# q and k transposed by DMA instead of TensorE, and three accumulators for the projections, in a layer of banded and dilated attention

## What was changed

The transposes are taken from TensorE. SyncE's queue issues them as DMA transposes from `qkb` to `kT` and `qT`, placed two pieces behind the tile's last P; QK keeps its place and waits for them. `qkb` grows, so that two tiles of the B groups fit (A still has one place). The PSUM bank is a third accumulator of the projections. The identity goes. In the output part sixteen semaphores are merged into two, which frees them.

```diff
     def take_acc():
-        b = count["acc"] % 2
+        b = count["acc"] % 3
@@ make_plan
         for j0 in [None] + (list(range(0, g["nqc"], 4)) if t["full"] else []):
-            st = put(i, 4, op="T", t=t, j0=j0, use=count["tr"])
-            count["tr"] += 1
+            st = put(t["p"][-1]["i"] + 2, 8.5, op="T", t=t, j0=j0)
             t["tr"].append(st)
             i += gap
+        tt[t["n"] % 2] += len(t["tr"])
+        t["tT"] = tt[t["n"] % 2]
@@ buffers
-        qkb = sb("qkb", [128, 1152], BF16, nxt())
+        qkb = sb("qkb", [128, 1536], BF16, nxt())
-            p_nd0, p_nd1, acc0, acc1, p_tr, p_cu = (...)
+            p_nd0, p_nd1, acc0, acc1, acc2, p_cu = (...)
-        p_acc, p_nd = [acc0, acc1], [p_nd0, p_nd1]
+        p_acc, p_nd = [acc0, acc1, acc2], [p_nd0, p_nd1]
@@ pe_attention
-                elif op == "T":
...
-                    for j, c in enumerate(src):
-                        mm = e.matmul(p_tr[:, j * 128:(j + 1) * 128], lhsT=qkb[:, c:c + 128], rhs=ident, start=True, stop=True)
-                    mm.then_inc(tr_full, 1)
                 elif op == "QK":
-                    e.wait_ge(tr_free, t["tr"][1 + st["hf"]]["use"] + 1)
+                    e.wait_ge(tT[n % 2], 16 * t["tT"])
+                    e.wait_ge(tT[st["kt"]["n"] % 2], 16 * st["kt"]["tT"])
@@ act_attention
-                elif op == "T" and st["j0"] is not None:
...
-                    e.activation(out=qT[:, st["j0"] // 4, t["fi"] % 2], in_=p_tr[:].rearrange("p (a b) -> p a b", a=4),
-                                 func=AF.Copy).then_inc(tr_free, 1)
@@ dve_attention
-                elif op == "T" and st["j0"] is None:
...
-                    e.tensor_copy(out=kT[:, t["kv"], 0:g["nch"], :],
-                                  in_=p_tr[:, 0:128 * g["nch"]].rearrange("p (a b) -> p a b", a=g["nch"])).then_inc(tr_free, 1)
@@ pool_attention, op R (rope and pack)
-                    if n:
-                        e.wait_ge(tr_full, tr_last[n - 1] + 1)
+                    if n >= 2:
+                        e.wait_ge(tT[n % 2], 16 * tiles[n - 2]["tT"])
+                    if n and g["isA"]:
+                        e.wait_ge(tT[(n - 1) % 2], 16 * tiles[n - 1]["tT"])
+                    o = 0 if g["isA"] else 768 * (n % 2)
...
-                        e.tensor_copy(out=qkb[:, 0:nq], in_=qf[:, 0:nq])
+                        e.tensor_copy(out=qkb[:, o:o + nq], in_=qf[:, 0:nq])
...
@@ sp_attention
+                elif op == "T":
+                    o = 0 if g["isA"] else 768 * (n % 2)
+                    if st["j0"] is None:
+                        e.wait_ge(packed, n + 1)
+                        if t["kv_before"] is not None:
+                            e.wait_ge(st_full, t["kv_before"] + 1)
+                        o += g["nq"]
+                        e.dma_start_transpose(out=kT[:, t["kv"], 0:g["nch"], :], in_=qkb[:, o:o + g["nk"]]).then_inc(tT[n % 2], 16)
+                    else:
+                        old = t["full_two_before"]
...
+                        if old:
+                            e.wait_ge(st_full, old["units"][-1]["last_u"] + 1)
...
+                        o += 128 * st["j0"]
+                        e.dma_start_transpose(out=qT[:, st["j0"] // 4, t["fi"] % 2], in_=qkb[:, o:o + 512]).then_inc(tT[n % 2], 16)
```

More of the change, by code:

```diff
@@ L33 @@
 M_CUR, M_PA_H, M_PB_H, M_PA, M_PB, M_S1, M_S4, M_S16 = 0, 128, 256, 384, 512, 640, 768, 896
-M_CA, M_CB0, M_CB1, M_ID = 1024, 1032, 1040, 1056
-NMASK = 1184
+M_CA, M_CB0, M_CB1 = 1024, 1032, 1040
+NMASK = 1056
 XT0 = {"f16": 0, "f4": 33, "nat": 54}
@@ L77, in make_plan @@
     tiles, pieces, at = [], [], {}
-    use = [0, 0]
-    count = dict(acc=0, u=0, unit=0, c=0, tr=0)
+    use = [0, 0, 0]
+    count = dict(acc=0, u=0, unit=0, c=0)
     def put(i, prio, **st):
@@ L147, in make_plan @@
         t["two_before"] = tiles[t["n"] - 2] if t["n"] >= 2 else None
-    cur, last_full, kv_user = 0, [], {}
+    cur, last_full, kv_user, tt = 0, [], {}, [0, 0]
     for t in tiles:
@@ L373, in build_program @@
         stats = [sb(f"stats{i}", [128, 4, 6], F32, nxt()) for i in range(4)]
-        ident = maskt[:, M_ID:M_ID + 128]
         W0 = nxt()
@@ L440, in build_program @@
             p_st = s.enter_context(nc.psum_tensor("p_st", [128, 1024], F32))
-            p_nd0, p_nd1, acc0, acc1, p_tr, p_cu = (s.enter_context(nc.psum_tensor(n, [128, 512], F32))
-                                                    for n in ("p_nd0", "p_nd1", "p_acc0", "p_acc1", "p_tr", "p_cu"))
-        p_acc, p_nd = [acc0, acc1], [p_nd0, p_nd1]
+            p_nd0, p_nd1, acc0, acc1, acc2, p_cu = (s.enter_context(nc.psum_tensor(n, [128, 512], F32))
+                                                    for n in ("p_nd0", "p_nd1", "p_acc0", "p_acc1", "p_acc2", "p_cu"))
+        p_acc, p_nd = [acc0, acc1, acc2], [p_nd0, p_nd1]
         with ExitStack() as s:
@@ L454, in build_program @@
         x_in, xa_in, xs_done = sems("x_in", 4), sems("xa_in", 4), sems("xs_done", 4)
-        acc_full, acc_free = sems("acc_full", 2), sems("acc_free", 2)
-        tr_full, tr_free = sem("tr_full"), sem("tr_free")
+        acc_full, acc_free = sems("acc_full", 3), sems("acc_free", 3)
+        tT = sems("tT", 2)
         roped, packed, bd_done = sem("roped"), sem("packed"), sem("bd_done")
@@ L469, in build_program @@
         mT_in, wo_in, hs_in = sems("mT_in", 2), sems("wo_in", 4), sems("hs_in", 8)
-        o_full, o_free = sems("o_full", 8), sems("o_free", 8)
+        o_full, o_free = sem("o_full"), sem("o_free")
         h_stat, h_aggr, h_sqrt, h_rstd, hn_g, hn_rdy = (sem(n) for n in ("h_stat", "h_aggr", "h_sqrt", "h_rstd", "hn_g", "hn_rdy"))
@@ L518, in build_program @@
         c_step = {st["c"]: st for st in steps if st["op"] == "CL"}
-        tr_last = {t["n"]: t["tr"][-1]["use"] for t in tiles}
         bd_tiles = [plan["samp"][nm] for nm in ("B2", "B1", "B0", "A")]
@@ L692, in pe_output @@
                     if it == 0:
-                        e.wait_ge(tr_free, plan["count"]["tr"])
                         e.wait_ge(c_fin, 64)
+                        e.wait_ge(acc_free[2], plan["use"][2])
                     if it == 1:
@@ L734, in pe_output @@
                 if x["u"]:
-                    e.wait_ge(o_free[b], x["u"])
+                    e.wait_ge(o_free, x["no"] - 7)
                 elif b == 0:
@@ L743, in pe_output @@
                                   start=(k == 0), stop=(k == 15))
-                mm.then_inc(o_full[b], 1)
+                mm.then_inc(o_full, 1)
         def out_order():
@@ L751, in out_order @@
                 for cg, tl in order:
-                    yield dict(n=n, cg=cg, tl=tl, tile=t0 + tl, b=no % 8, u=no // 8, last=(cg == 3))
+                    yield dict(n=n, cg=cg, tl=tl, tile=t0 + tl, no=no, b=no % 8, u=no // 8, last=(cg == 3))
                     no += 1
@@ L803, in act_attention @@
                     sigmoid(e, st, g, [(c2 + j, slice(256 * j, 256 * j + 256)) for j in range(2)])
-                elif op == "T" and st["j0"] is not None:
[L805 to L812, removed]
-                    e.activation(out=qT[:, st["j0"] // 4, t["fi"] % 2], in_=p_tr[:].rearrange("p (a b) -> p a b", a=4),
-                                 func=AF.Copy).then_inc(tr_free, 1)
                 elif op == "BD":
-                    e.wait_ge(tr_free, t["tr"][-1]["use"] + 1)
+                    e.wait_ge(tT[n % 2], 16 * t["tT"])
                     if g["isA"]:
@@ L942, in dve_attention @@
                     op_.then_inc(acc_free[st["bank"]], 1)
-                elif op == "T" and st["j0"] is None:
-                    e.wait_ge(tr_full, st["use"] + 1)
-                    if t["kv_before"] is not None:
-                        e.wait_ge(st_full, t["kv_before"] + 1)
-                    e.tensor_copy(out=kT[:, t["kv"], 0:g["nch"], :],
-                                  in_=p_tr[:, 0:128 * g["nch"]].rearrange("p (a b) -> p a b", a=g["nch"])).then_inc(tr_free, 1)
                 elif op == "QK":
@@ L951, in dve_attention @@
                     if st["u"] == 0:
-                        e.wait_ge(mask_in, 32)
+                        e.wait_ge(mask_in, 16)
                     pt = PT[st["u"] % 2][:].rearrange("p (a b) -> p a b", a=8)
@@ L1108, in dve_output @@
                 hc = h[:, cg * 512:(cg + 1) * 512]
-                e.wait_ge(o_full[b], x["u"] + 1)
+                e.wait_ge(o_full, x["no"] + 1)
                 if cg == 0:
                     e.wait_ge(hs_in[i % 8], 16 * (i // 8 + 1))
-                e.scalar_tensor_tensor(out=hc, in0=hc, scalar=ALPHA, in1=po[b][:], op0=ALU.mult, op1=ALU.add).then_inc(o_free[b], 1)
-                e.wait_ge(o_free[b], x["u"] + 1)
+                e.scalar_tensor_tensor(out=hc, in0=hc, scalar=ALPHA, in1=po[b][:], op0=ALU.mult, op1=ALU.add).then_inc(o_free, 1)
+                e.wait_ge(o_free, x["no"] + 1)
                 op_ = e.bn_stats(out=stats[i % 4][:, cg, :], in_=hc)
@@ L1194, in pool_attention @@
```

(21 more changed lines are left out.)

## What the kernel has to compute

```python
def _in_proj(x, w_in, b_in):            # qa ka va za | 3 x (qb kb vb) | zb ga gb
    parts = jnp.split(x @ w_in + b_in, SPLIT_POINTS, axis=-1)
    ...
def _prompt_layer(x, ...):              # 2 x 8192 tokens; the sample layer: 128 x 8 tokens with caches
    qa, ka = _rope(qa, pos), _rope(ka, pos)
    oa, _ = _banded_attention(qa, ka, va, A_WINDOW - 1, sink_a...)
    for (win, dil), q, k, v in zip(((128, 1), (512, 4), (2048, 16)), qb, kb, vb):
        q, k = _rope(q, pos), _rope(k, pos)
        o, lse = _banded_attention(_fold(q, dil), _fold(k, dil), _fold(v, dil), win // dil, None)
        ...
    ob = _combine_dilations(outs, lses)
    y = _out_proj(x, oa, ob, za, zb, ga, gb, ...)   # silu and sigmoid gates, two branches, w_out, layer norm
```

## Baseline

| | us |
|---|---|
| median of 3 runs (lowest, highest) | 2048.74 (2045.66, 2063.91) |
| the profiled execution: its own time | 2063.55 |
| its span on the slowest core (all cores: 2024.4 to 2062.0) | 2062.0 |
| TensorE busy | 1890.5 (92%) |
| VectorE, ScalarE, GpSimd busy | 877.0, 572.1, 557.3 |

### Its profile

How to read it: one execution, slowest core, us unless ns; L and a number is a source line. 1 busy time by engine, 2 the same in 40 slices (tenths; PEclk the granted TensorE clock), 3 DMA queues, 4 the chain that set the end, 5 groups by cost and what they waited for, 6 DMA issues and landing times.

```text
span 2062.0 us, 33763 instructions; the slowest of 8 cores (2024.4 to 2062.0 us)
## 1 busy us (share of the span) xinstructions
PE 1890.5 (92%) x11462; PEld 983.1 (48%) x11638; DVE 877.0 (43%) x1529; ACT 572.1 (28%) x880; POOL 557.3 (27%) x1176
## 2 busy tenths in 40 slices
PE   5899999998999888889897699999999999989997
PEld 1344444445555545556554254445444544434443
DVE  1344455564565436566666311111111111119877
ACT  0233332222444425456665211111111111100000
POOL 3454555554444422223222011111111111100000
PEclk9788999999999999999999799999999999999999
DMA  9758699979886566676646557876876774596732
GB/s 155 122 102 141 115 157 168 156 141 168 178 167 124 108 126 156 164 149 155 166 102 165 167 121 153 154 165 139 156 151 143 144 152 100 95 233 227 255 113 82
DMA packets 74166, 305.90 MB, mean 148 GB/s; under 512 B 21776, under 2 KB 33296, under 8 KB 62992
## 3 DMA queue, kind: packets, MB, share of 16 engines
q0 software_dynamic: 30384, 124.57, 39.2%
q10 hardware_dynamic: 3584, 89.27, 17.2%
q1 hardware_dynamic: 40032, 89.89, 13.6%
HBM read 383.83 MB, written 131.60 MB: 250 GB/s over the span
## 4 chain that ended last, share of the span: by engine, by line
PE 73%; DMA 11%; DVE 5%; issue 5%; ACT 5%; POOL 2%; DVEq 0%; ACTq 0%; SPq 0%; POOLq 0%
PE p_acc L571 21%; PE p_gb L707 11%; PE p_ga L702 11%; PE p_o L742 10%; PE p_ma L718 6%; DMA cbk<-ck_b 5%; PE p_acc L593 4%; PE p_mb L723 3%; PE p_nd L648 3%; DMA xT<-xt 2%; PE p_tr L619 1%; DMA m_s<-mo 1%; ACT biasKV L770 1%; PE p_st L633 1%; DMA hs<-xo 1%
## 5 line engine op out<-in xcount | busy, mean ns | idle before, releaser
L571 PE MATMUL p_acc<-w,xT 128*128 128x512 bf16 (+1 forms) x2712 | 650.1, 385 | 38.5 <-DMA w<-w_b2kv 16.0
L571 PEld LDWEIGHTS p_acc<-w,xT 128*128 128x128 bf16 x2800 | 266.5, 101 | 311.4 <-issue 125.6
L1100 DVE TENSOR_TENSOR tA<-p_ma,sa 128x512 f32<-128x512 f32 (+1 forms) x80 | 48.9, 612 | 539.8 <-PE p_ma L718 517.2
L742 PE MATMUL p_o<-wo,mT 128*128 128x512 bf16 x1066 | 235.9, 381 | 11.2 <-DVE hs L1112 9.3
L707 PE MATMUL p_gb<-xg,wch 128*128 128x512 bf16 (+1 forms) x1264 | 244.7, 347 | 0.0
L702 PE MATMUL p_ga<-xg,wch 128*128 128x512 bf16 (+1 forms) x1264 | 244.7, 347 | 0.0
L831 ACT ACTIVATE PT<-p_st 128x1024 bf16<-128x1024 f32 x165 | 167.8, 1017 | 182.5 <-PE p_st L633 127.0
L593 PE MATMUL p_acc<-xT,w 128*128 128x256 bf16 x1536 | 188.7, 279 | 0.0
L1240 POOL TENSOR_TENSOR mo<-tA,tB 128x512 bf16<-128x512 f32 x64 | 68.0, 1062 | 407.5 <-DVE tB L1103 407.5
L955 DVE TENSOR_TENSOR PT<-PT,maskt 128x1024 bf16<-128x1024 bf16 x165 | 123.4, 749 | 127.6 <-ACT PT L831 126.1
L742 PEld LDWEIGHTS p_o<-wo,mT 128*128 128x128 bf16 x1088 | 106.7, 98 | 140.2 <-issue 13.5
(11 more groups left out here) (134 smaller groups left out, 2006.7 us busy)
## 6 DMA issues: line engine op xcount, KB each, us to landing
sst_b<-cache_b ACTq DMA_DIRECT2D x64, 1020.0 KB, 8.1
xT<-xt POOLq DMA_DIRECT2D x73, 512.0 KB, 9.5
wch<-wch POOLq DMA_DIRECT2D x16, 1408.0 KB, 27.5
hs<-xo SPq DMA_DIRECT2D x17, 1024.0 KB, 9.4
cbk<-ck_b POOLq DMA_DIRECT2D x16, 1024.0 KB, 15.4
y<-hs SPq DMA_DIRECT2D x16, 1024.0 KB, 5.0
sst_b<-cache_b ACTq DMA_DIRECT2D x16, 1008.0 KB, 10.9
xs<-xT SPq DMA_DIRECT2D x17, 512.0 KB, 10.5
```

The costliest lines, as they stand in the source:

```text
L571: mm = e.matmul(p_acc[st["bank"]][:, 0:st["w"]], lhsT=xT[n % 4][:, k, :], rhs=wslot[st["slot"]][:, k, 0:st["w"]], start=(k == 0), stop=(k ...
L742: mm = e.matmul(po[b][:], lhsT=mT[n % 2][:, k, tl * 128:(tl + 1) * 128], rhs=wo[cg][:, k, :], start=(k == 0), stop=(k == 15))
```

## On the chip

The kernel now needs 10.2% more time.

The kernel after the change takes 2263.07 us (median of 4 runs, 2248.27 to 2267.17), the one before beside it 2049.16 us: a ratio of 1.1016, 95% interval 1.0943 to 1.1089. It is 10% slower, 214 us. The prediction said 2110 us, in a range of 1985 to 2300. Shares of the loss are differences of the ratios, turned into microseconds with the 2047 us of before.

What follows compares the result with a forecast made beforehand. The prediction took TensorE to bound the attention part. From 2048.7 us it took off a gain of 70 and added 130 (115 of QK stalls, 15 of delayed loads): 2109 us, predicted as 2110, range 1985 to 2300.

Steps and rivals of the forecast that it cites:

- TensorE bounds the stage, and a stall at QK holds up the projections behind it: Attention part, about 50 to 1150 us: TensorE hardly pauses and runs its queue in order, so work removed is time saved.
- The gain: 58.4 us of transposing matmuls and a dozen of waits, 70 us: On TensorE: 502 transposing matmuls of 58.4 us go, plus a dozen us of the waits before them; whole gain 70 us.
- The third accumulator: Projections: it can only help with the 38.5 us of idle before them, 16.0 us of which is waiting for weights.
- The room: 5.8 us from the last pack to QK in a B1 tile: B1 tile: last pack ends at 408.36 us, QK begins at 414.13, leaving 5.8 us for the k and q transposes.
- Both transposes done 10 us after the pack, so 4 us too late, 2 us where stalls share, 115 us in all: QK stalls: 4 us for 16 B2 tiles, 2 for 17 of B1, 1 for 17 of B0, none for A; 115 us.
- 15 us for loads that the transposes delay: Loads of x and caches: delayed by the transposes' traffic, costing another 15 us.
- A transpose much slower than a plain transfer, the reason given for the long upper side: DMA transposes: if much slower than a plain transfer, the loss would be several times larger, so the range is long upwards.
- The way to the other side, landings within the 5.8 us and about 1980 us: Transpose pair lands within 5.8 us even beside loads, waits stay hidden, about 1980 us; faster by over 1% had chance 0.28.

## Afterwards

### Why the prediction was wrong

The main cause of the 10% is that QK stands at a fixed place in TensorE's order, and the q and k that it needs now come through DMA engines that are busy with loads at just that moment. On the slowest core TensorE waits 253.0 us for transposed q in 32 stalls, 198.5 us of them in groups B2 and B1, the first 653 us, where 185 us of the loss lie. With the loads of x and caches cut down, the same DMA transposes landed in 3 us in place of 9 to 10, the wait fell to 73.6 us and the kernel took 1.010 times the time before, in place of 1.102; the same cut made the kernel before only 1.4% faster. So the loads beside the transposes are shown to be what makes the change cost 10% and not 2.4%.

The direction was forecast, and the measured 2263 us lie inside the range of 1985 to 2300, but the loss is 214 us and not 61. The range reached so far up for the case of a transpose that is much slower than a plain transfer, which is the smaller part of what happened; that it holds the result is in part luck.

Point by point:

- **TensorE bounds the stage, and a stall at QK holds up the projections behind it.** Right. TensorE's idle time grew by 219 us on core 1, whose span grew by 237 us (by 198.5 and 199.7 us between the slowest cores of the two profiles).
- **The gain: 58.4 us of transposing matmuls and a dozen of waits, 70 us.** Most of it did not arrive. The 58.4 us are the recorded intervals of the transposes, which overlap the matmuls behind them: from start to start they took about 34 us, so this term was read too high. And TensorE's busy time is 1891.7 us against 1890.5 all the same. In groups B2 and B1, where most of the stalls are, the granted clock fell on core 1 from 1.00 to 0.82, so TensorE spent part of it at 1.2 in place of 2.4 GHz, and it was busy for 402.4 us in place of 378.2 with fewer matmuls. With the loads cut down the change cost 49 us at 73.6 us of waiting on the slowest core: some 25 us had come back, an estimate from these two. The third accumulator gives nothing that the time shows: with two the ratio to before was 1.1015, with three 1.1016, and 7.8 us of waiting for an accumulator came back.
- **The room: 5.8 us from the last pack to QK in a B1 tile.** Right as read, and it matters: with QK put 3 pieces (of eight matmuls, 1.9 us) later in B2 and 4 in B1, the wait in these groups fell from 171 to 105 us (medians of the eight cores) and the time to 1.068 of before, with transposes that landed no sooner.
- **Both transposes done 10 us after the pack, so 4 us too late, 2 us where stalls share, 115 us in all.** This is the step that failed: the cost of the stalls, 115 us in the sum, measured 253.0 us. The medians were near the 10 us (8.9 us for k, 10.4 us for q, issued 1.25 us later), but the sum needed the whole spread, and that reaches 27.9 us. The 25 stalls in B2 and B1 are 7.9 us long on average and up to 24.2 us, 198.5 us and not 98; B0 and A gave 54.5 us and not 17. The estimate came from the median of 7.3 us of a store of 256 KB in long rows, and such a store, with few large packets, is no model of a transpose. What a transpose meets: GpSimd, done with the pack, issues the next x tile, a cache chunk or weights in the same microsecond. The first packet of a k transpose then came 3.4 us after its issue at the median (1.3 us with the loads cut down), and after more than 4.5 us in one stall of 17.38 us, while the loads moved 79 packets. After that the queues took turns, 320 packets to 320, 0.25 KB against 3.5 KB each.
- **15 us for loads that the transposes delay.** Did not happen: TensorE waits 3.9 us for x against 5.6 us before, and no longer for caches (19.0 us before); 6.3 us for a group's q weights are new.
- **A transpose much slower than a plain transfer, the reason given for the long upper side.** Partly so. Plain copies in pieces of the same 256 bytes took 1.078 of before, copies in rows of 512 and 1024 bytes 1.046. So of the 10.2% about 2.4 (48 us, give or take 15) go with the transposing and 3.2 (66 us) with the small packets. The remaining 4.6 (94 us) stay even with copies in long rows, so the long upper side of the range had the right sign and a small part of the reason. The Trainium skill, "Advanced Engine Details and Errata", section "X-Bar Transpose (TRN2)", says that "TRN2 transpose DMAs are as fast as regular DMAs"; here the quickest landings of q nearly agree (2.5 us against 2.3 us for plain copies in 256-byte pieces; for k 2.5 against 1.8), the whole kernel does not (1.102 of before against 1.078).
- **The way to the other side, landings within the 5.8 us and about 1980 us.** Not reached: even with cut loads and landings of 3 us at the median the kernel after was 2.4% slower than the kernel before with the same cut. The weights were still loaded in full there, some landings took up to 22.2 us, and 73.6 us of waiting were left.

Not settled: why the first packet is 3 to 5 us late, and why transposing costs some 48 us beside plain copies of equal pieces. The trace has stretches with next to no packets on either queue (29 packets in 3 us), in which packets of 4 KB take 2 us. Packets of the loads that took over 1.5 us were 281 beside the transposes (903 us together) and 77 beside the plain copies (127 us), so such packets come with the transposing; that they are the 48 us was not shown. Plain copies in long rows were not tried together with cut loads, so how the 94 us divide between late first packets and turns is open. Nor was a larger `qkb` tried, for whose room GpSimd waits 258.9 us.

### What to carry to other kernels

Before an engine's work is handed to DMA, find the moment when its result is asked for, and what other queues issue at the same moment; set the room against the longest landings under that load, not against the median, since every late one stops an in-order engine. Work taken off the bounding engine (34 us here, from start to start) is worth nothing if a wait of a few microseconds a tile comes in its place. Read such work from the starts of the matmuls around it, not from its own row, and compare the same core before and after. Where it must be DMA, look at the size of the packets (66 us here), at the room before the consumer (69 us for some 6 to 8 us more of it), and above all at the loads beside it (188 us with x and caches cut, of which 29 us came without the transposes too).

### What the runs showed of the hardware

- Two queues on the same DMA engines share by packets and not by bytes: 320 packets of 0.25 KB beside 320 of 3.5 KB in 6 us.
- A transfer issued 0.6 us behind a large load moved no packet for 5.2 us, while the load moved 135; this was the slowest of its kind. A k transpose beside the loads had its first packet after 3.4 us at the median, with the loads cut after 1.3 us. With the loads cut, a transpose of 64 to 128 KB landed 2.3 us after its issue at best and in 3 to 3.5 us at the median.
- Beside DMA transposes 281 of some 18,000 packets of 4 KB on another queue took over 1.5 us, beside plain copies in pieces of the same 256 bytes 77.
- The records of successive matmuls overlap: 502 of 128 columns, listed with 58.4 us, took about 34 us from start to start.
- A DMA transpose occupied SyncE's queue for 1.15 to 1.35 us at the median, a plain copy of q for 0.55 to 0.6 us.
